# Depthwise convolution split over three engines, modulation rows packed in one PSUM bank

## The chip, the core and the metric

The kernel runs on one core of a Trainium2 chip. The metric is the device time of one execution in microseconds (us). TensorE does the matrix products and writes PSUM; VectorE, ScalarE and GpSimd do elementwise work; the SyncE queue (SP) and GpSimd's queue issue transfers.

## What is computed

The reference is a two-layer backbone over 256 latent and 256 context tokens, D = 1024, fp32. Layer 0 mixes with a Conformer convolution module, layer 1 with windowed attention; each is followed by a routed mixture of 16 experts. The change touches layer 0's convolution and the products of the conditioning vectors (`c` and `c_ctx`) with `w_mod`:

```python
parts = jnp.split(jax.nn.silu(cond) @ w_mod + b_mod, 6, axis=-1)      # for c and for c_ctx, both layers

u = h @ w_pw1 + b_pw1
a, gate = jnp.split(u, 2, axis=-1)
u = a * jax.nn.sigmoid(gate)
u = lax.conv_general_dilated(u, w_dw[:, None, :], padding=[(15, 15)],  # 31 taps, one filter per channel
        feature_group_count=CONV_CH, ...) + b_dw
u = jax.nn.silu(_layernorm(u, ln_g, ln_b))
return u @ w_pw2 + b_pw2
```

## The kernel before

The convolution stage works on eight chunks `m` of 128 channels. A tile holds a chunk's channels on the partitions and 2 x 256 tokens (latent and context) along the row, so it is 128x512. Every engine runs its own instruction stream in order, and semaphores tie the streams together; the order in each stream is written out by hand.

**TensorE**, per chunk `m` (L814 to L829): eight fp32 products for the gate half of chunk m+1 into bank 6 (`pw1_half(m + 1, 1, 6, g_ps)`), then, after VectorE has taken bank 5 (`v_ready`), eight for the value half of chunk m+1 into bank 5 (`a_ps`); then three taps of chunk m as products with a diagonal matrix `dg` (L821, bank 7, `taps_ps`); then the modulation rows (L827): 2048 columns each of five thirds `q` of the two layers' `w_mod`, row slice `m`, four column groups `g` side by side, into bank `q`, accumulated over all eight chunks. The trace counts two instructions for each fp32 product. After the eight chunks TensorE sums the columns for the layer norm (L834), as each chunk's `conv_done` comes.

**ScalarE**, per chunk (L598 to L604): the sigmoid of the gate from bank 6 into `sg`, then the three diagonal matrices `dg`. After the last chunk it copies the five banks of modulation rows to `modb` (L607), and signals `mod_row`.

**VectorE**, per chunk (L1088 to L1110): the gated value into the padded tile `vpad` (L1094), taps 0 to 27 one instruction each (L1100, L1101, L1104), even taps summed in `u`, odd taps in `odd_sum`, then the two sums added (L1106) and TensorE's taps from bank 7 added (L1109, `conv_done`).

**GpSimd** issues transfers: once `mod_row` has come it adds `modb` to rows in HBM (`mod_d`, L483), waits for that to land, loads the scale and shift rows that the later stages want (L476, L489), and clears the dispatch buffer `xs_d` (L495). SP waits for the same rows (`mods_out`) before it asks for expert 1's gate weights.

**SP** loads the slices of `w_mod` (5 MB a chunk, double-buffered): the slice of chunk k is asked for when TensorE has used that of chunk k-2 (`mod_used`), slice 1 when `a_ps` is 2 (L332 to L342). When all are used it asks for `w_pw2` and expert 0.

After the convolution come the layer norm, the product with `w_pw2` (L848), the residual, the second norm and the router, and the experts. GpSimd has no arithmetic in the convolution stage before the change.

## Time and profile before

| | us |
|---|---|
| median of three runs | 1148.7 |
| lowest, highest | 1148.23, 1150.11 |
| the profiled execution's own time | 1147.67 |
| its span | 1146.1 |
| TensorE busy | 923.3 (81%) |
| VectorE busy | 423.8 (37%) |
| ScalarE busy | 192.5 (17%) |
| GpSimd busy | 112.5 (10%) |

The span runs from the first to the last instruction; the profiled execution's own time is 1.6 us longer. The busy shares are means over stages with different limits, so they say little about one stage. The convolution stage runs from 55.98 us, when VectorE makes the first gated value, to 223.9 us, when it adds the last tile.

### The profile page before, as it was taken

The numbers are of one execution on the slowest core, as the hardware profiler recorded it, in microseconds if no ns is written. First come the engines' busy times: TensorE is split into PE (matmuls) and PEld (weight loads), VectorE is DVE, ScalarE is ACT, GpSimd is POOL, SyncE is SP. The second block draws the span as 40 slices with busy tenths as digits, with TensorE's granted clock in tenths as the row PEclk, the third lists the DMA queues.
The fourth block names the chain that finished last, engine by engine and source line by source line (L and its number), as shares of the span: only waits on it lengthen the run. The fifth ranks groups of instructions, "written<-read, shape, count | busy, mean of one in ns | idle before, by whom it ended". The sixth has DMA issues, their size and how long they took to land.

```text
span 1146.1 us, 11522 instructions
## 1 busy us (share of the span) xinstructions
PE 923.3 (81%) x3926; PEld 374.9 (33%) x3927; DVE 423.8 (37%) x862; ACT 192.5 (17%) x398; POOL 112.5 (10%) x191
## 2 busy tenths in 40 slices
PE   3999999679805989999998199898727999788780
PEld 2543343234401323333332044464312333222220
DVE  1299999846431111111111234683331111110113
ACT  3210010142300000000000232584200000000002
POOL 0100000210030111111110400000020111011002
PEclk9899999889857989999999689899858999899895
DMA  9997575596466799858999804503463889999954
GB/s 365 354 375 324 220 297 217 227 412 262 186 264 245 276 422 417 330 182 357 400 421 439 299 31 165 220 2 147 172 250 148 311 338 421 421 422 421 420 242 156
DMA packets 58748, 331.70 MB, mean 289 GB/s; under 512 B 5792, under 2 KB 14032, under 8 KB 29903
## 3 DMA queue, kind: packets, MB, share of 16 engines
q1 hardware_dynamic: 42272, 278.41, 60.3%
q0 software_dynamic: 15920, 52.18, 12.1%
q8 instruction: 28, 0.46, 0.2%
q10 hardware_dynamic: 510, 0.51, 0.1%
q14 instruction: 18, 0.14, 0.0%
HBM read 304.26 MB, written 26.90 MB: 289 GB/s over the span
## 4 chain that ended last, share of the span: by engine, by line
PE 44%; DMA 27%; issue 12%; DVE 10%; ACT 3%; POOL 1%; SPq 1%; DVEq 1%; POOLq 0%; ACTq 0%
DMA W<-in_moe_w_up 21%; PE bank L887 15%; PE bank L848 7%; PE bank L899 7%; PE bank L979 5%; PE bank L749 2%; DMA W<-in_w_mod 2%; DVE odd_sum L1104 2%; DVE P L1104 2%; PE bank L1011 2%; PE bank L1028 2%; PE bank L804 1%; DMA W<-xs_d,slot 1%; ACT W L714 1%; DMA P<-xs_d 1%
## 5 line engine op out<-in xcount | busy, mean ns | idle before, releaser
L887 PE MATMUL bank<-W,P 128*64 128x512 f32 x1280 | 307.1, 635 | 50.7 <-DMA W<-in_moe_w_up 34.3
L887 PEld LDWEIGHTS bank<-W,P 128*64 128x64 f32 x1280 | 94.4, 145 | 234.6 <-issue 229.3
L1232 DVE COPY P<-bank 128x512 f32<-128x512 f32 x42 | 29.1, 692 | 363.5 <-PE bank L749 363.5
L899 PE MATMUL bank<-W,P 128*64 128x512 f32 x640 | 146.2, 598 | 1.1 <-DVE P L1248 1.1
L804 PE MATMUL bank<-W 128*128 128x512 f32 x256 | 113.2, 601 | 1.6 <-DVE W L1085 1.6
L848 PE MATMUL bank<-W,P 128*128 128x512 f32 x192 | 85.4, 607 | 6.6 <-ACT P L621 5.9
L749 PE MATMUL bank<-small,P 128*128 128x128 f32 x248 | 48.7, 307 | 47.0 <-DVE P L1238 43.6
L517 POOL DMA_DIRECT2D xs_d<-E x76 | 40.2, 531 | 467.2 <-ACT E L660 464.3
L1104 DVE SCALAR_TENSOR_TENSOR odd_sum<-vpad,par,odd_sum 128x512 f32<-128x512 f32 x104 | 77.5, 746 | 0.0
L1104 DVE SCALAR_TENSOR_TENSOR P<-vpad,par,P 128x512 f32 x104 | 77.5, 746 | 0.0
L654 ACT ACTIVATE P<-bank 128x256 f32<-128x256 f32 x40 | 15.4, 384 | 331.5 <-PE bank L887 331.4
L804 PEld LDWEIGHTS bank<-W 128*128 128x128 f32 x256 | 48.7, 193 | 65.4 <-issue 65.4
L899 PEld LDWEIGHTS bank<-W,P 128*64 128x64 f32 x640 | 42.8, 136 | 76.0 <-issue 76.0
L749 PEld LDWEIGHTS bank<-small,P 128*128 128x128 f32 x248 | 30.9, 164 | 110.9 <-issue 63.3
L979 PE MATMUL bank<-W,P 128*128 128x512 f32 x128 | 58.2, 614 | 1.7 <-ACT P L582 1.7
L848 PEld LDWEIGHTS bank<-W,P 128*128 128x128 f32 x192 | 37.3, 195 | 54.2 <-issue 51.7
L1248 DVE COPY P<-bank 128x256 f32<-128x256 f32 x40 | 17.0, 425 | 94.7 <-PE bank L749 94.7
L660 ACT ACTIVATE E<-bank 128x512 f32<-128x512 f32 x38 | 22.7, 597 | 145.3 <-PE bank L899 145.3
L1238 DVE COPY P<-P 128x512 f32<-128x512 f32 x44 | 27.3, 621 | 35.1 <-DMA P<-xs_d 35.1
L979 PEld LDWEIGHTS bank<-W,P 128*128 128x128 f32 x128 | 25.0, 198 | 32.4 <-issue 32.4
L827 PE MATMUL bank<-W,cs 128*32 128x512 f32 x288 | 32.6, 595 | 0.0
L756 PE MATMUL bank<-small,W 128*128 128x128 f32 x64 | 9.9, 312 | 28.1 <-ACT W L683 25.3
(226 smaller groups left out, 702.4 us busy)
## 6 DMA issues: line engine op xcount, KB each, us to landing
W<-in_moe_w_gate SPq DMA_DIRECT2D x32, 2048.0 KB, 11.0
W<-in_moe_w_up SPq DMA_DIRECT2D x32, 2048.0 KB, 15.5
W<-in_moe_w_down SPq DMA_DIRECT2D x32, 2048.0 KB, 16.0
W<-in_w_mod SPq DMA_DIRECT2D x16, 2048.0 KB, 11.7
W<-in_w_mod SPq DMA_DIRECT2D x12, 1024.0 KB, 14.9
P<-xs_d POOLq DMA_DIRECT2D x44, 256.0 KB, 7.1
xs_d<-E POOLq DMA_DIRECT2D x76, 128.0 KB, 6.1
xs_d<-zrow POOLq DMA_DIRECT2D x1, 8704.0 KB, 46.5
```

The costliest lines, as they stand in the source:

```text
L517: pool.dma_start(xs_d[bass.ds(at, tile), h * D // g:(h + 1) * D // g], src[h * tile:(h + 1) * tile, 0:D // g]).then_inc(signal, 16)
L749: last = nc.tensor.transpose(dst[:, i * P:(i + 1) * P], src, ident)
L804: last = nc.tensor.matmul(bank[b][:, :], pw1[m // 2][:, j, half, m % 2 * P:(m % 2 + 1) * P], hT0[:, j, :], start=(n == 0), stop=(n == KD - 1))
L827: last = nc.tensor.matmul(bank[q][32 * g:32 * g + 32, :], cs[:, m, :], modk_w[m % 2][q][:, g * HALF:(g + 1) * HALF], start=(m == 0), stop= ...
L848: last = nc.tensor.matmul(bank[2 * t + half][:, :], lhs[:, j, t * P:(t + 1) * P], rhs[:, j, half * HALF:(half + 1) * HALF], start=(j == 0) ...
L887: last = nc.tensor.matmul(bank[0][TILES[l] * h:TILES[l] * (h + 1), 0:2 * F // g].rearrange("p (u f) -> p u f", u=2), xt[:, j, q, :], gu_w[ ...
L899: last = nc.tensor.matmul(bank[2][TILES[l] * h:TILES[l] * (h + 1), 0:D // g], ht[:, j, q, :], d_w[slot][:, n * q + j, h * D // g:(h + 1) * ...
L979: last = nc.tensor.matmul(bank[b][:, :], hT1[:, j, t * P:(t + 1) * P], wqkv[:, j, cols * HALF:(cols + 1) * HALF], start=(j == 0), stop=(j ...
L1011: last = nc.tensor.matmul(bank[6 + m // 4 % 2][HD * hh:HD * (hh + 1), (pair % 4) * P:(pair % 4 + 1) * P], vv[:, k, kv * HD:(kv + 1) * HD], ...
L1104: V_.scalar_tensor_tensor(sums[k % 2], vpad[:, b, :, k:k + SEQ], wdw[:, k, bass.ds(m, 1)], sums[k % 2], ALU.mult, ALU.add).then_inc(conv_o ...
L1232: V_.tensor_copy(XT[l].rearrange("p (j q t) -> p j q t", j=n, q=g), bank[4][:, 0:D // g].rearrange("p (j t q) -> p j q t", j=n, q=g)).then ...
L1238: V_.tensor_copy(Xs[:, 0:D // g].rearrange("p (j c) -> p j c", c=P), X[b][:, 0:D // g].rearrange("p (c j) -> p j c", c=P)).then_inc(x_read ...
```

## The change

Taps 0 to 19 stay on VectorE, now with both partial sums in PSUM (banks 1 and 2 for even chunks, 3 and 4 for odd ones). Taps 20 to 30 become 11 products on ScalarE (`vpad` times a column of `wdw`): the first goes straight to `u[:, m]`, the ten others into three rotating tiles `prod`, and GpSimd adds each to `u[:, m]`. VectorE adds the two PSUM sums of a chunk to `u` after the sixth tap of the next chunk (`finish`). TensorE's three taps, `dg` and bank 7's use in this stage are gone. The five groups of modulation rows no longer have a bank each: the two columns of `cs` that hold the conditioning vectors stand at a different offset of a 32-column window for each `q`, so all five accumulate in different rows of bank 0, and one copy in place of five takes them to `modb`. The transfers that add them to HBM come after all of GpSimd's adds. The loops over chunks are written out in full.

```diff
-PE_TAPS = 3
-DVE_TAPS = TAPS - PE_TAPS
+DVE_TAPS = 20
+PROD_TAPS = TAPS - DVE_TAPS
+PB = 3
...
-        cs = sb("cs", [P, KD, 32])
+        cs = sb("cs", [P, KD, 64])
+        c_cols = [cs[:, k, 30:32] for k in range(KD)]
+        c_wide = [[cs[:, k, 30 - 2 * q:62 - 2 * q] for q in range(5)] for k in range(KD)]
...
-        modb = R[:, 12288:12288 + 5 * HALF].rearrange("p (q n) -> p q n", q=5)
+        modb = R[:, 12288:12288 + HALF]
...
+            for m in range(KD):
+                for i in range(1, PROD_TAPS):
+                    n = m * (PROD_TAPS - 1) + i - 1
+                    pool.wait_ge(prod_ready, m * PROD_TAPS + i + 1)
+                    if n:
+                        pool.wait_ge(prod_added, n)
+                    nc.gpsimd.tensor_tensor(u[:, m, :], u[:, m, :], prod[:, n % PB, :], ALU.add).then_inc(prod_added, 1)
+            pool.wait_ge(prod_added, KD * (PROD_TAPS - 1))
             pool.wait_ge(mods_out, 32)
             pool.wait_ge(mod_row, 2)
             for g in range(4):
-                pool.dma_start(mod_d[1:6, :, g * HALF:(g + 1) * HALF].rearrange("q r n -> r q n"), modb[32 * g:32 * g + 2, :, :], accum_op=ALU.add).then_inc(mods_out, 16)
+                pool.dma_start(mod_d[1:6, :, g * HALF:(g + 1) * HALF].rearrange("q r n -> (q r) n"), modb[32 * g:32 * g + 10, :], accum_op=ALU.add).then_inc(mods_out, 16)
...
+            for m in range(KD):
+                act.wait_ge(g_ps, m + 1)
+                act.wait_ge(v_ready, m + CREDIT)
+                nc.scalar.activation(sg[:, :], bank[6][:, :], ACT.Sigmoid, bias=b1_c[:, 1, m:m + 1]).then_inc(sg_ready, 1)
+                act.wait_ge(v_ready, m + 1 + CREDIT)
+                for i in range(PROD_TAPS):
+                    k, n = DVE_TAPS + i, m * (PROD_TAPS - 1) + i - 1
+                    if i and n >= PB:
+                        act.wait_ge(prod_added, n - PB + 1)
+                    to = prod[:, n % PB, :] if i else u[:, m, :]
+                    nc.scalar.activation(to.rearrange("p (s t) -> p s t", s=2), vpad[:, m % 2, :, k:k + SEQ], ACT.Copy,
+                                         scale=wdw[:, k, m:m + 1]).then_inc(prod_ready, 1)
             act.wait_ge(mod_used, KD)
-            for q in range(5):
-                last = nc.scalar.activation(modb[:, q, :], bank[q][:, :], ACT.Copy)
-            last.then_inc(mod_row, 1)
+            nc.scalar.activation(modb, bank[0][:, :], ACT.Copy).then_inc(mod_row, 1)
...
-                pe.wait_ge(dg_ready, m + 1)
-                if m:
-                    pe.wait_ge(conv_done, m)
-                for i in range(PE_TAPS):
-                    last = nc.tensor.matmul(bank[7][:, :].rearrange("p (s t) -> p s t", s=2), dg[:, m % 2, i * P:(i + 1) * P],
-                                            vpad[:, m % 2, :, DVE_TAPS + i:DVE_TAPS + i + SEQ], start=(i == 0), stop=(i == PE_TAPS - 1))
-                last.then_inc(taps_ps, 1)
                 pe.wait_ge(modk_in[m % 2], 48 * (m // 2 + 1))
                 for q in range(5):
                     for g in range(4):
-                        last = nc.tensor.matmul(bank[q][32 * g:32 * g + 32, :], cs[:, m, :], modk_w[m % 2][q][:, g * HALF:(g + 1) * HALF],
-                                                start=(m == 0), stop=(m == KD - 1))
+                        last = nc.tensor.matmul(bank[0][32 * g:32 * g + 32, :], c_wide[m][q], modk_w[m % 2][q][:, g * HALF:(g + 1) * HALF],
+                                                start=(m == 0 and q == 0), stop=(m == KD - 1 and q == 4))
                 last.then_inc(mod_used, 1)
...
+            sums = [[bank[1 + 2 * b + o][:, :].rearrange("p (s t) -> p s t", s=2) for o in range(2)] for b in range(2)]
+            conv = Order(dve, conv_order)
+
+            def finish(m):
+                even, odd = bank[1 + 2 * (m % 2)][:, :], bank[2 + 2 * (m % 2)][:, :]
+                dve.wait_ge(prod_added, (m + 1) * (PROD_TAPS - 1))
+                dve.wait_ge(conv_order, last_sum[m])
+                conv.step(V_.tensor_tensor(u[:, m, :], even, u[:, m, :], ALU.add))
+                V_.tensor_tensor(u[:, m, :], odd, u[:, m, :], ALU.add).then_inc(conv_done, 1)
+
+            last_sum = []
+            for m in range(KD):
+                b = m % 2
+                dve.wait_ge(a_ps, m + 1)
+                dve.wait_ge(sg_ready, m + 1)
+                if m >= 2:
+                    dve.wait_ge(prod_ready, (m - 1) * PROD_TAPS)
+                    dve.wait_ge(conv_order, last_sum[m - 2])
+                    dve.wait_ge(conv_done, m - 1)
...
+                for k in range(DVE_TAPS):
+                    tap, to = vpad[:, b, :, k:k + SEQ], sums[b][k % 2]
+                    if k == 0:
+                        conv.then(V_.tensor_scalar(to, tap, wdw[:, k, m:m + 1], bdw_c[:, m:m + 1], ALU.mult, ALU.add))
+                    elif k == 1:
+                        conv.then(V_.tensor_scalar(to, tap, wdw[:, k, m:m + 1], None, ALU.mult))
+                    else:
+                        dve.wait_ge(conv_order, done[k - 2])
+                        conv.then(V_.scalar_tensor_tensor(to, tap, wdw[:, k, m:m + 1], to, ALU.mult, ALU.add))
+                    done.append(conv.n)
+                    if k == 5 and m:
+                        finish(m - 1)
+                last_sum.append(conv.n)
+            finish(KD - 1)
```

## Rows read from the trace of the kernel before

**Rows 1.** Chain that ended last, end of the convolution: start, duration, engine, what

```profile
221.30 0.37 issue
221.67 0.76 DVE odd_sum L1104
222.46 0.70 DVE P L1106
223.18 0.70 DVE P L1109
223.92 2.09 PE bank L834 x2
226.03 0.61 ACT W L610
```

**Rows 2.** Busy time by chosen stretch: chunk 0, chunk 6, chunk 7 of the convolution

```profile
core 0: us, PE busy (x) PEld busy (x) DVE busy (x) ACT busy (x) POOL busy (x), PEclk, DMA share, GB/s
55.98:76.81 20.83, 20.83 (x79) 8.33 (x78) 20.30 (x31) 1.56 (x4) 0.00 (x0) 1.00 0.87 354
...
182.43:203.22 20.79, 19.73 (x76) 7.65 (x74) 20.30 (x31) 1.56 (x4) 0.00 (x0) 1.00 0.58 243
203.22:223.92 20.70, 13.48 (x60) 4.83 (x60) 20.30 (x31) 2.56 (x5) 3.72 (x4) 0.93 0.54 204
```

**Rows 3.** Timeline of TensorE: start, duration, line, operation, count, idle before it

```profile
69.36 2.74 PE L821 MATMUL bank<-vpad,dg 128*128 128x512 f32 x6
...
76.47 14.00 PE L804 MATMUL bank<-W 128*128 128x512 f32 x32
90.30 2.74 PE L821 MATMUL bank<-vpad,dg 128*128 128x512 f32 x6
92.97 4.50 PE L827 MATMUL bank<-W,cs 128*32 128x512 f32 x40
...
211.23 6.28 PE L834 MATMUL bank<-P,small 128*128 128x512 f32 x14
223.92 2.08 PE L834 MATMUL bank<-P,small 128*128 128x512 f32 x2 [6.41 <-DVE P L1109]
```

**Rows 4.** Timeline of VectorE, chunk 5, up to the first instruction of chunk 6

```profile
161.11 0.75 DVE L1094 SCALAR_TENSOR_TENSOR vpad<-bank,par,sg 128x512 f32<-128x512 f32 x1
162.13 0.55 DVE L1100 TENSOR_SCALAR P<-vpad,par 128x512 f32 x1 [0.28 <-DVE vpad L1094]
162.60 0.48 DVE L1101 TENSOR_SCALAR odd_sum<-vpad,par 128x512 f32<-128x512 f32 x1
162.99 0.74 DVE L1104 SCALAR_TENSOR_TENSOR P<-vpad,par,P 128x512 f32 x1
163.66 0.74 DVE L1104 SCALAR_TENSOR_TENSOR odd_sum<-vpad,par,odd_sum 128x512 f32<-128x512 f32 x1
...
180.33 0.69 DVE L1106 TENSOR_TENSOR P<-P,odd_sum 128x512 f32 x1
181.06 0.69 DVE L1109 TENSOR_TENSOR P<-P,bank 128x512 f32 x1
182.43 0.75 DVE L1094 SCALAR_TENSOR_TENSOR vpad<-bank,par,sg 128x512 f32<-128x512 f32 x1 [0.69 <-DVE P L1109]
```

**Rows 5.** Groups of GpSimd: out, shape, count, busy, mean ns, idle before

```profile
L446 POOL MEMSET vpad<- 128x1144 f32 x1 | 1.1, 1051 | 0.0
...
L493 POOL MEMSET zrow<- 128x512 f32 x1 | 0.5, 543 | 0.0
```

**Rows 6.** Timeline of GpSimd and VectorE together, layer norm of the convolution

```profile
226.66 4.91 DVE L1115 TENSOR_TENSOR P<-P,W 128x512 f32<-128x512 f32 x8 [2.80 <-ACT W L610]
...
229.96 0.54 POOL L493 MEMSET zrow<- 128x512 f32 x1
...
230.80 1.75 POOL L495 DMA_DIRECT2D xs_d<-zrow  x1 [0.30 <-POOL zrow L493]
```

**Rows 7.** Groups of ScalarE: a 128x512 pass over SBUF, a table load

```profile
L601 ACT ACT_TABLE_LOAD x4 | 5.1, 1283 | 64.6 <-PE bank L804 64.6
...
L616 ACT ACTIVATE W<-P 128x512 f32<-128x512 f32 x4 | 2.5, 630 | 2.8 <-PE bank L838 2.1 <-DVE P L1115 0.8
```

**Rows 8.** Busy time by chosen stretch, for the transfers of the first slices

```profile
68.00:69.50 1.50, 1.50 (x5) 0.70 (x4) 1.50 (x3) 0.00 (x0) 0.00 (x0) 1.00 0.08 33
...
96.00:98.00 2.00, 2.00 (x18) 0.62 (x11) 1.40 (x3) 0.00 (x0) 0.00 (x0) 1.00 0.02 8
```

**Rows 9.** Timeline of SP's queue: transfers issued

```profile
69.56 0.33 SPq L338 DMA_DIRECT2D W<-in_w_mod  x1
```

**Rows 10.** Timeline of GpSimd: the modulation rows to HBM and back

```profile
214.62 3.72 POOL L483 DMA_DIRECT2D mod_d<-W  x4 [171.47 <-ACT W L607]
224.93 0.82 POOL L476 DMA_DIRECT2D mod<-mod_d  x1 [6.58 <-DMA mod_d<-W]
```

**Rows 11.** Group of VectorE: first step of the residual, and what it waited for

```profile
L1137 DVE TENSOR_TENSOR W<-bank,W 128x512 f32<-128x512 f32 x8 | 5.5, 691 | 10.4 <-PE bank L848 10.2
```

**Rows 12.** Busy time by chosen stretch, around the end of the convolution

```profile
216.00:221.00 5.00, 1.51 (x4) 0.38 (x2) 5.00 (x8) 0.00 (x0) 2.35 (x3) 0.98 1.02 385
221.00:226.00 5.00, 2.08 (x2) 0.50 (x2) 2.80 (x5) 0.00 (x0) 1.07 (x2) 0.50 1.05 411
226.00:231.00 5.00, 2.93 (x4) 1.25 (x5) 4.34 (x8) 2.46 (x4) 4.70 (x10) 0.50 1.01 406
```

More of the change, by code:

```diff
@@ L150, in backbone @@
         A1 = sb("A1", [P, 2, 2, KD])
-        zrow = sb("zrow", [P, HALF])
+        zrow = prod[:, 0, :]
         ssq = sb("ssq", [P, NT])
@@ L240, in backbone @@
         xnT_ps, xnT_act, xnT_dve = sem("xnT_ps"), sem("xnT_act"), sem("xnT_dve")
-        dg_ready, taps_ps = sem("dg_ready"), sem("taps_ps")
+        prod_ready, prod_added = sem("prod_ready"), sem("prod_added")
         modk_in = [sem(f"modk_in{i}") for i in range(2)]
@@ L570, in _ @@
             act.wait_ge(cs_zero, 2)
[L571 removed]
+            nc.scalar.activation(cs[:, :, 30:32].rearrange("p j r -> p r j"), cT[:, :, :], ACT.Silu).then_inc(cs_ready, 1)
             for t in range(NT):
@@ L595, in _ @@
                 last.then_inc(hT_act, 1)
-            with act.Fori(0, KD // 2) as mm:
-                for b in range(2):
-                    m = 2 * mm + b
-                    act.wait_ge(g_ps, m + 1)
-                    act.wait_ge(v_ready, m + CREDIT)
-                    nc.scalar.activation(sg[:, :], bank[6][:, :], ACT.Sigmoid, bias=b1_c[:, 1, bass.ds(m, 1)]).then_inc(sg_ready, 1)
-                    for i in range(PE_TAPS):
-                        last = nc.scalar.activation(dg[:, b, i * P:(i + 1) * P], ident, ACT.Copy, scale=wdw[:, DVE_TAPS + i, bass.ds(m, 1)])
-                    last.then_inc(dg_ready, 1)
+            for m in range(KD):
[10 more added lines that the diff above has]
+                                         scale=wdw[:, k, m:m + 1]).then_inc(prod_ready, 1)
             act.wait_ge(mod_used, KD)
-            for q in range(5):
-                last = nc.scalar.activation(modb[:, q, :], bank[q][:, :], ACT.Copy)
-            last.then_inc(mod_row, 1)
+            nc.scalar.activation(modb, bank[0][:, :], ACT.Copy).then_inc(mod_row, 1)
             act.wait_ge(sum_ps, 1)
@@ L771, in _ @@
                 for g in range(4):
-                    last = nc.tensor.matmul(bank[0][32 * g:32 * g + 32, :], cs[:, k, :], mod0_w[k][:, g * HALF:(g + 1) * HALF],
+                    last = nc.tensor.matmul(bank[0][32 * g:32 * g + 32, :], c_wide[k][0], mod0_w[k][:, g * HALF:(g + 1) * HALF],
                                             start=(k == 0), stop=(k == KD - 2))
@@ L791, in _ @@
                     last = nc.tensor.matmul(bank[1 + g][:, 2 * i:2 * i + 2], mod0_w[KD - 1][:, g * HALF + i * P:g * HALF + (i + 1) * P],
-                                            cs[:, KD - 1, 0:2], start=False, stop=(i == 3))
+                                            c_cols[KD - 1], start=False, stop=(i == 3))
             last.then_inc(mod_cols, 1)
@@ L816, in _ @@
                     pw1_half(m + 1, 0, 5, a_ps)
-                pe.wait_ge(dg_ready, m + 1)
-                if m:
-                    pe.wait_ge(conv_done, m)
-                for i in range(PE_TAPS):
-                    last = nc.tensor.matmul(bank[7][:, :].rearrange("p (s t) -> p s t", s=2), dg[:, m % 2, i * P:(i + 1) * P],
-                                            vpad[:, m % 2, :, DVE_TAPS + i:DVE_TAPS + i + SEQ], start=(i == 0), stop=(i == PE_TAPS - 1))
-                last.then_inc(taps_ps, 1)
                 pe.wait_ge(modk_in[m % 2], 48 * (m // 2 + 1))
@@ new lines, in _ @@
+            last_sum = []
[7 more added lines that the diff above has]
+                    dve.wait_ge(conv_done, m - 1)
+                V_.scalar_tensor_tensor(vpad[:, b, :, PAD:PAD + SEQ], bank[5][:, :].rearrange("p (s t) -> p s t", s=2), b1_c[:, 0, m:m + 1],
+                                        sg[:, :].rearrange("p (s t) -> p s t", s=2), ALU.add, ALU.mult).then_inc(v_ready, 1)
+                dve.wait_ge(v_ready, m + 1 + CREDIT)
+                done = []
+                for k in range(DVE_TAPS):
[11 more added lines that the diff above has]
+                last_sum.append(conv.n)
```

29 lines of the change are left out of this document (3 added, 26 removed).

## The prediction

> **What bounds the kernel now.** I read the chain of waits first: from 56 to 224 us it runs along VectorE's taps almost without a break, and leaves it only for TensorE's column sum at 223.92 [rows 1]. Then the convolution stage cut at the starts of VectorE's gated values [rows 2]: VectorE is busy 20.30 of every 20.8 us, but TensorE is busy too, 20.83 of 20.83 us in chunk 0. So two engines are full, and what the change is worth depends on both. TensorE's timeline [rows 3] gives its period: from one group of diagonal taps to the next, 69.36 to 90.30, 20.94 us, without a gap. In it the sixteen products of `w_pw1` take 13.83 (76.47 to 90.30), the three taps 2.67 (90.30 to 92.97) and the modulation rows the rest, 4.44. VectorE's own timeline [rows 4] gives 21.32 for a chunk that ends a loop body (0.69 of idle at the branch) and 20.79 for one that doesn't [rows 2], a mean of 21.05. VectorE is the bound by 0.1 us a chunk, and TensorE stands right behind it. The reader is to see this above all: taking a third of VectorE's work away moves the bound to TensorE.
>
> **The change part by part.** I follow the last gated value, then what comes after it.
>
> *TensorE.* The taps go, and the products and modulation rows stay: 20.94 - 2.67 = 18.27 us a chunk. That five groups accumulate in one bank should cost nothing: the eight products of a half of `w_pw1` also accumulate in one bank, back to back, in the 14.00 us row [rows 3]. The value half of chunk 1 still ends near 69.4, where the first taps begin now. The slice of `w_mod` of chunk 0 has landed by then: DMA is at 0.08 of its rate from 68 to 69.5 [rows 8]; this cover is thin, about 1 us. Slice 1 is asked for at 69.56 as before [rows 9], slice 2 some 2.7 us earlier; both are in by 96 now [rows 8], so a slice takes about 13 us, under 18.27, and slice 1 is wanted at 69.4 + 18.27 = 87.7 while it should be in at 83 or so. So the value half of chunk 7 is ready at 69.4 + 6 x 18.27 = 179.0, and VectorE makes the last gated value at 179.1 in place of 203.2, if nobody else holds it up.
>
> *VectorE.* A chunk costs now 1.02 from the gated value to the first tap, 0.86 for taps 0 and 1, then 26 taps from 162.99 to 180.33, 0.667 each, and two adds of 0.73 [rows 4]. New: 1.02, two first taps, 18 x 0.667 = 12.0, two adds 1.46. No row shows VectorE writing PSUM. The add with a PSUM input takes 0.69 like the add without one [rows 4], so reading costs nothing. For the first two taps I allow from 0.86 (as now) to 1.33 (they lose whatever makes them shorter than the others), and take 1.33. For the others the price of a PSUM destination lies between 0 and the 0.08 us by which an instruction's 0.74 exceeds its spacing of 0.667, should none of it overlap any more; I take 0, as for the input. That makes 15.8 us, and at most 15.8 + 22 x 0.08 = 17.6, both under 18.27. A gain below 0 (a PSUM write quicker than one to SBUF) would change nothing for the same reason, outside the tail. The loop's branch, 0.69 every other chunk, goes too.
>
> The Trainium skill's page "VectorE: DVE Perf Modes", section "The TRN2 errata", gives an instruction with a PSUM source 62 cycles more than one with SBUF sources, which as an estimate is 0.065 us each and 1.4 us a chunk. The equal adds of [rows 4] don't show that; with it a chunk would be 17.2 us, still under TensorE's, and only the tail would be 1.4 us longer.
>
> *ScalarE and GpSimd.* Eleven products at 0.63 or a little less [rows 7] are under 7 us; the spacing is set by GpSimd, since only three product tiles rotate. The trace has no addition on GpSimd. Its fills give the nearest price: 1.051 us for 1144 elements and 0.543 for 512 [rows 5], so 0.80 ns an element, 0.41 us for a stream of 512, and 0.13 fixed. An add moves three streams, two in and one out: at least 0.54 (all at once), at most 0.13 + 3 x 0.41 = 1.36 (one after the other). I take 1.2, near the upper end. Each add also waits for the one before it to be complete; the fill and the instruction that waits for it are 0.30 apart [rows 6]. So 1.5 us an add, from 0.8 to 1.7. Ten make 15.0 a chunk, under 18.27: GpSimd keeps up to 1.8 us an add.
>
> The Trainium skill's "GPSIMD Engine Reference", section "Performance versus the Vector engine", has a GpSimd add at 1.96 times VectorE's. With this trace's 0.69 for the latter that is an estimate of 1.35 us, and the tail would be 1.5 us longer than by my 1.2.
>
> The new order on ScalarE matters: queued behind the eleven products of chunk m is the sigmoid of chunk m+1, for which both VectorE's gated value and TensorE's next gate half wait. The last product waits for seven adds, so it is through about 2.3 + 7 x 1.5 + 0.6 = 13.4 after the gated value; with sigmoid and even a table load of 1.28 [rows 7] it is 15.4, and it is wanted at 18.27. Hidden, with 2.9 us to spare. `finish` of chunk m-1 waits for GpSimd after tap 5: its adds are done 17.3 after the gated value, and wanted some 23 after it.
>
> *The tail.* After the last gated value (179.1) VectorE needs 1.02 + 1.33 + 12.0 and the `finish` of chunk 6, 1.46: 194.9. GpSimd's first add waits for two products: 179.1 + 1.0 + 1.3, so 181.4, and its tenth ends at 196.4. The two last adds come behind it: 197.9. Today the end is 223.9 [rows 2]. **The convolution ends 26.0 us earlier**: 24.1 from TensorE's period (and the branch), 1.9 from the shorter tail.
>
> *Behind it.* GpSimd's transfers of the modulation rows come after its adds now: at 196.4 in place of 214.6, so 1.5 before the end of the convolution where it was 9.3 before it; they are back 10.3 us after their start [rows 10]. The rows for the residual, expert 1's gate weights and the clearing of `xs_d` so start some 8 us later against the rest. Now VectorE waits 10.2 us in all for the product with `w_pw2` in the residuals [rows 11], so a start up to 10 us later is absorbed; if that cover were short, the excess would be paid once. `w_pw2` itself is asked for when TensorE has used the last slice, 179.0 + 2 x 4.44 = 187.9, about 10 us before the end where it was 12.6. Cost of this part: 0.
>
> TensorE's clock: it did the sums of seven chunks by 217.5 and then sat idle for 6.41 us [rows 3]. The granted clock was 0.98 from 216 to 221, and 0.50, the 1.2 GHz level, from 221 to 231 [rows 12], in which the last column sum took 2.08 us, against 0.9 for one of the seven before (6.28 / 7). After the change the seven sums end at 194.2, and the idle time is 3.7 us. If the clock stays up, the last sum is 1.2 us shorter and the first squares' sums perhaps 1.6 together. I count half of 2.8: 1.4, from 0 to 2.8.
>
> The sum: 1147.67 (the profiled execution) - 26.0 - 1.4 = 1120.3. The median is 1.0 above that execution, so **1121 us**.
>
> **The rivals.**
> *A: the forecast, TensorE's period rules.* For it: TensorE without a gap [rows 2, 3]. With adds on GpSimd of 1.2 us in all and the clock kept it is 1118, and with adds at 1.7 us 1123.
> *B: GpSimd rules.* An add with its wait costs over 1.8 us. GpSimd's first add starts at 56.0 + 2.3 = 58.3, so the stage ends at 58.3 + 80 x add + 1.5: at 1.9 us 211.9, so 12.0 gained, and 1137; at 1.8, 1129. For it: nothing in the trace bounds the add but fills; against it: even three streams in turn give 1.7.
> *C: writing PSUM slows VectorE's taps* by more than their 0.08 of overlap. At 0.15 each, 15.8 + 3.3 = 19.1 a chunk, end at 56 + 8 x 19.1 + 1 = 209.8, 14 gained, 1135. Against: the add that reads PSUM.
> *D: slower than before: VectorE and GpSimd can't work on SBUF at the same time.* Each add would then hold up VectorE. A chunk would be 15.8 + 10 x 1.2 = 27.8 us, end 56 + 8 x 27.8 = 278, 54 later: 1203. It decides from a shared time of 5.2 us a chunk on, where a chunk passes 21.0 (half an add each). Against it: the fill at 229.96 lies wholly beside VectorE's eight adds, which keep 4.91 for eight, with 0.54 for the fill, as by its slope [rows 5, 6]; but a fill only writes. The Trainium skill's "SBUF — State Buffer", section "Who interferes with whom", says that a VectorE instruction with at most one SBUF input, outside the two-port modes, doesn't contend with GpSimd. Of the taps the sums are in PSUM now; by that rule D falls.
> *E: the change gives back behind the convolution what it gains.* The later modulation rows are over 10 us late, or slice 0 comes late and TensorE idles: a few us, 1125 to 1130.
>
> **How the numbers follow.** A 0.64, B 0.12, C 0.08, D 0.06, E 0.06, anything else 0.04. The likeliest is A with 1121. Downward all of A's bounds together give 1117, and 2 us for the later stages, 1115. Upward the range takes in A, E and the near half of B (to 1.83 us an add): 1131. Outside are C, D, the rest of B and the other, about 0.2. About 0.2% (2.3 us) is what a measurement of this kernel can tell from no change: faster 0.91 (A, B, C, E and half of the rest), same 0.02, slower 0.07 (D and a little).
>
> **What would show it.** TensorE's timeline: from one modulation group to the next 18.3 us without idle time, the last gated value at 179. VectorE: spacing of the taps 0.66 to 0.75 and an idle time of 1 to 2.5 us before each gated value, released by TensorE. GpSimd: adds of about 1.2 us, spaced 1.5. The last VectorE add ends near 198, waiting for GpSimd. Wrong would be: VectorE never idle before the gated value (C), GpSimd's adds back to back and ScalarE's sigmoid late (B), taps or adds with two durations, long where they overlap (D), a DVE idle time at the residual or a late `w_pw2` (E).

## The result, and the profile after

| | before | after |
|---|---|---|
| median, lowest to highest (us) | 1149.0, 1148.2 to 1150.1 (4 runs) | 1111.1, 1109.4 to 1113.9 (4 runs) |
| ratio, 95% interval | | 0.9688, 0.9665 to 0.9711 |
| profiled execution, its span | 1147.67, 1146.1 | 1113.88, 1112.3 |

The kernel is 3.1% faster. The forecast was 1121 us and the range ended at 1115, so the change was worth 10 us more than the sum said. The profiled execution of the kernel after is the slowest of its four, 2.8 us above their median, and that of the kernel before is 1.3 us below its own, so the profiles show 33.8 us of the 37.9 between the medians.

Busy times of the kernel after, from its page:

```profile
PE 901.8 (81%) x3878; PEld 366.0 (33%) x3879; DVE 384.2 (35%) x798; ACT 239.9 (22%) x455; POOL 214.2 (19%) x271
```

TensorE's timeline after (start, duration, line, operation, count, idle before it), chunks 6 and 7:

```profile
144.15 3.64 PE L831 MATMUL bank<-W,cs 128*32 128x512 f32 x32
...
148.58 14.00 PE L815 MATMUL bank<-W 128*128 128x512 f32 x32
162.51 4.50 PE L831 MATMUL bank<-W,cs 128*32 128x512 f32 x40
...
198.73 1.13 PE L838 MATMUL bank<-P,small 128*128 128x512 f32 x2 [2.87 <-DVE P L1101]
```

This answers to [rows 3]. The three taps between products and modulation rows are gone, the rest keeps its durations, 4.50 for modulation rows that all go to one bank among them, and there is no gap: 162.51 - 144.15 = 18.36 us a chunk.

VectorE's timeline after, one chunk:

```profile
162.62 0.75 DVE L1112 SCALAR_TENSOR_TENSOR vpad<-bank,par,sg 128x512 f32<-128x512 f32 x1 [2.93 <-PE bank L815]
163.41 0.81 DVE L1119 TENSOR_SCALAR bank<-vpad,par 128x512 f32<-128x512 f32 x1
164.13 0.74 DVE L1121 TENSOR_SCALAR bank<-vpad,par 128x512 f32<-128x512 f32 x1
164.78 2.72 DVE L1124 SCALAR_TENSOR_TENSOR bank<-vpad,par,bank 128x512 f32<-128x512 f32 x4
167.41 0.68 DVE L1100 TENSOR_TENSOR P<-bank,P 128x512 f32<-128x512 f32 x1
168.13 0.69 DVE L1101 TENSOR_TENSOR P<-bank,P 128x512 f32<-128x512 f32 x1
168.74 9.31 DVE L1124 SCALAR_TENSOR_TENSOR bank<-vpad,par,bank 128x512 f32<-128x512 f32 x14
180.98 0.75 DVE L1112 SCALAR_TENSOR_TENSOR vpad<-bank,par,sg 128x512 f32<-128x512 f32 x1 [2.93 <-PE bank L815]
```

Against [rows 4]: VectorE now waits 2.93 us in each chunk, and TensorE releases it. Taps in PSUM are spaced as in SBUF, 9.31 us for fourteen. Only the first two, which were 0.55 and 0.48 long, are 0.81 and 0.74, and start 0.72 and 0.65 ahead of what follows. Without its wait a chunk takes VectorE 18.36 - 2.93 = 15.4 us.

GpSimd's timeline after:

```profile
164.82 14.02 POOL L488 TENSOR_TENSOR P<-P,prod 128x512 f32<-128x512 f32 x10 [4.34 <-ACT prod L616]
183.18 14.05 POOL L488 TENSOR_TENSOR P<-P,prod 128x512 f32<-128x512 f32 x10 [4.34 <-ACT prod L616]
197.54 3.38 POOL L493 DMA_DIRECT2D mod_d<-W  x4 [0.31 <-POOL P L488]
```

And the groups of GpSimd, VectorE and ScalarE in this stage after (count, busy, mean ns, idle before and what ended it):

```profile
L488 POOL TENSOR_TENSOR P<-P,prod 128x512 f32<-128x512 f32 x80 | 101.9, 1273 | 52.5 <-ACT prod L616 41.7 <-POOL P L488 0.5
...
L1124 DVE SCALAR_TENSOR_TENSOR bank<-vpad,par,bank 128x512 f32<-128x512 f32 x144 | 96.1, 748 | 0.0
...
L616 ACT ACTIVATE P<-vpad,par 128x512 f32<-128x512 f32 x8 | 5.8, 723 | 43.0 <-DVE vpad L1112 43.0
```

Ten adds take 14.0 us, so 1.42 each with the wait for the one before, and GpSimd idles 4.34 a chunk. The chain of waits goes in this stage along TensorE (L815, L831) up to the last gated value, then through ScalarE's first products and GpSimd's ten adds, and ends in VectorE's last two:

```profile
167.01 13.95 PE bank L815 x32
...
196.00 1.24 POOL P L488
197.26 0.70 DVE P L1100
197.99 0.70 DVE P L1101
```

The convolution ends at 198.7, where it was 223.9. To find the rest of the 33.8 us by which the span is shorter (1146.1 - 1112.3), I cut both traces at GpSimd's first indirect transfer of each dispatch and gather. GpSimd's timeline before, then after:

```profile
327.64 1.03 POOL L505 DMA_INDIRECT xs_d<-W,slot  x1 [95.08 <-DVE slot L1224]
...
641.41 0.99 POOL L548 DMA_INDIRECT W<-xs_d,slot  x1 [5.05 <-DMA xs_d<-P]
...
840.81 0.99 POOL L505 DMA_INDIRECT xs_d<-P,slot  x1 [186.95 <-DVE slot L1224]
...
1124.77 1.00 POOL L548 DMA_INDIRECT W<-xs_d,slot  x1 [4.04 <-DMA xs_d<-P]
```

```profile
302.37 1.05 POOL L515 DMA_INDIRECT xs_d<-W,slot  x1 [88.64 <-DVE slot L1242]
...
615.87 1.01 POOL L558 DMA_INDIRECT W<-xs_d,slot  x1 [4.75 <-issue]
...
812.73 0.99 POOL L515 DMA_INDIRECT xs_d<-P,slot  x1 [184.37 <-DVE slot L1242]
...
1090.85 1.01 POOL L558 DMA_INDIRECT W<-xs_d,slot  x1 [4.19 <-DMA xs_d<-P]
```

| stage, from these rows | before | after | gained |
|---|---|---|---|
| start to layer 0's dispatch | 327.6 | 302.4 | 25.3 |
| layer 0's experts | 313.8 | 313.5 | 0.3 |
| combine, attention, router | 199.4 | 196.9 | 2.5 |
| layer 1's experts | 284.0 | 278.1 | 5.8 |
| end | 21.3 | 21.5 | -0.1 |

Three quarters of the gain come before the first dispatch, where the change is. The other 8.5 us come from stages whose code is the same. Layer 1's experts first. TensorE's timeline at the second group of rows of that stage, before and then after:

```profile
866.87 0.50 PE L749 MATMUL bank<-small,P 128*128 128x128 f32 x2 [1.70 <-DVE P L1246]
873.90 2.83 PE L887 MATMUL bank<-W,P 128*64 128x512 f32 x6 [6.53 <-issue]
```

```profile
838.85 0.51 PE L760 MATMUL bank<-small,P 128*128 128x128 f32 x2 [1.70 <-DVE P L1264]
840.41 4.40 PE L891 MATMUL bank<-W,P 128*64 128x512 f32 x12 [1.06 <-issue]
```

TensorE waits 6.53 us ahead of the same product before and 1.06 after, each time for nothing that the profile shows ("issue"). The difference, 5.5 us, is near the 5.8 us of the stage. A new wait of this kind comes later in the stage after:

```profile
902.79 8.78 PE L891 MATMUL bank<-W,P 128*64 128x512 f32 x32 [2.48 <-issue]
```

Before has none over 0.85 us there. By these waits added up only 3.0 us would be gained, so the length of a stage is not its waits added up. What moved is where that product stands in TensorE's instructions: the change takes away 24 fp32 products, and the page counts 3926 - 3878 = 48 PE and 48 PEld instructions fewer. The transfers at that time say what it may be waiting for. The DMA queues of the kernel before, 866 to 871 us (packets, MB, share of the engines):

```profile
q1 hardware_dynamic: 209, 1.71, 85.3%
q8 instruction: 1, 0.02, 1.3%
```

The next expert's weights (asked for at 864.86 and 865.33) fill the engines, and one packet of instructions is moved beside them. After, the wait is over at 840.41, and from 835.5 to 840.5 us this is the only queue in the view, without a packet of instructions:

```profile
q1 hardware_dynamic: 94, 0.77, 51.9%
```

The page has 28 such packets in the whole span, 0.46 MB, so 16.4 KB each; the view doesn't name the engine that one is for. The theory for the runs below, called F: TensorE comes to the end of the instructions at hand, and their packet queues behind the weights or ahead of them, by the product's position. The rival, G: the changed convolution stage leaves the later stages in another rhythm.

The Trainium skill's page "Perfetto Trace Analysis", section "The 4-stage abstract model", has instructions of 64 bytes; as an estimate a packet of 16.4 KB is then 256 of them.

### The profile page after: what moved, and what is told of

Same layout as the page of the kernel before. It is cut to its first block, busy times and chain, and to the rows that moved or that the text cites. A ratio compares the mean times of both kernels' runs of the same rounds, so it can differ in the third digit from the quotient of the medians.

```text
span 1112.3 us, 11046 instructions
## 1 busy us (share of the span) xinstructions
PE 901.8 (81%) x3878; PEld 366.0 (33%) x3879; DVE 384.2 (35%) x798; ACT 239.9 (22%) x455; POOL 214.2 (19%) x271
## 4 chain that ended last, share of the span: by engine, by line
PE 57%; DMA 27%; DVE 5%; issue 3%; ACT 3%; POOL 2%; SPq 1%; POOLq 0%; ACTq 0%; DVEq 0%
DMA W<-in_moe_w_up 22%; PE bank L891 15%; PE bank L815 10%; PE bank L852 8%; PE bank L903 7%; PE bank L983 5%; PE bank L831 2%; PE bank L760 2%; DMA W<-in_w_mod 2%; PE bank L1015 2%; PE bank L1032 2%; POOL P L488 1%; DMA W<-xs_d,slot 1%; DMA P<-xs_d 1%; ACT W L725 1%
## 5 line engine op out<-in xcount | busy, mean ns | idle before, releaser
L815 PE MATMUL bank<-W 128*128 128x512 f32 x256 | 114.7, 608 | 1.6 <-DVE W L1089 1.6
L488 POOL TENSOR_TENSOR P<-P,prod 128x512 f32<-128x512 f32 x80 | 101.9, 1273 | 52.5 <-ACT prod L616 41.7
L1124 DVE SCALAR_TENSOR_TENSOR bank<-vpad,par,bank 128x512 f32<-128x512 f32 x144 | 96.1, 748 | 0.0
L665 ACT ACTIVATE P<-bank 128x256 f32<-128x256 f32 x40 | 15.4, 384 | 325.1 <-PE bank L891 325.1
L815 PEld LDWEIGHTS bank<-W 128*128 128x128 f32 x256 | 49.1, 194 | 66.5 <-issue 66.5
L616 ACT ACTIVATE prod<-vpad,par 128x512 f32<-128x512 f32 x80 | 56.0, 719 | 34.8 <-POOL P L488 34.8
L515 POOL DMA_INDIRECT xs_d<-P,slot x4 | 3.9, 978 | 185.3 <-DVE slot L1242 184.4
```

The lines of the kernel that those rows point to most:

```text
L488: nc.gpsimd.tensor_tensor(u[:, m, :], u[:, m, :], prod[:, n % PB, :], ALU.add).then_inc(prod_added, 1)
L616: nc.scalar.activation(to.rearrange("p (s t) -> p s t", s=2), vpad[:, m % 2, :, k:k + SEQ], ACT.Copy, scale=wdw[:, k, m:m + 1]).then_inc(p ...
L815: last = nc.tensor.matmul(bank[b][:, :], pw1[m // 2][:, j, half, m % 2 * P:(m % 2 + 1) * P], hT0[:, j, :], start=(n == 0), stop=(n == KD - 1))
L1124: conv.then(V_.scalar_tensor_tensor(to, tap, wdw[:, k, m:m + 1], to, ALU.mult, ALU.add))
```

## The experiments

Ratios are to the kernel before, run between them on the same chip, with 95% intervals. "Layer 1's wait" is the idle time of the row above.

**The two kernels again.** No edit.

> The kernel before, unchanged, for a second trace. In the first trace the last 920 us hold 8.6 us that the changed kernel's trace doesn't: TensorE waits 6.53 us with nothing that the profile names ahead of the second group of expert products of layer 1, where the changed kernel waits 1.06, and it computes three groups at the 1.2 GHz level where the other is at 2.4. Theory T1 (those waits belong to the program's layout in memory, since instruction packets queue behind weights): the wait comes back at the same place, 5 to 7 us. Theory T2 (chance from run to run): it moves by several us or is absent. The convolution ends at 223.9 by both.

> The changed kernel, unchanged, for a second trace and more times. Both theories: 1109 to 1114 us, 36 to 38 us under the kernel before, the convolution's last add ends at 198.7 within 0.3. T1: the wait ahead of the second expert group of layer 1 is 1 to 2 us again. T2: it is anything from 1 to 7.

Before: 1148.0 us, one execution. After: 1112.6 us, ratio 0.9695 (0.9673 to 0.9716). Before and after, the convolution ended at 223.8 and 197.3 us, and layer 1's wait was 6.72 and 1.06. Combine, attention and router took 199.1 and 195.0, layer 1's experts 284.0 and 278.1. So the result and both later gains repeat; the middle one has another size (4.1 for 2.5). Two expectations missed: the convolution ended 1.4 us earlier than in the first profile, where 0.3 was allowed, as it also started earlier (55.60 for 57.16), and the gain was 35.3 us where 36 to 38 was expected.

**Written-out loops alone.**

```diff
-            with act.Fori(0, KD // 2) as mm:
+            for mm in range(KD // 2):
...
-            with dve.Fori(0, KD // 2) as mm:
+            for mm in range(KD // 2):
```

> The kernel before with ScalarE's and VectorE's loops over the chunks written out, nothing else: TensorE's program is unchanged. VectorE loses the 0.69 us at the branch every second chunk and is then bound by TensorE's 20.94: the convolution should end 0.5 to 1 us earlier. T1 in its narrow form (only TensorE's own program sets its waits): 1148 us, less 1. T1 in a wide form (any engine's program moves all of them): another wait of up to 6 us comes or goes, 1142 to 1154. T2: 1148 less 1, with more spread.

1143.7 us, ratio 0.9958 (0.9941 to 0.9974), 4 us where under 1 was expected. The last tile was added at 220.8, 3.1 us earlier, although the first gated value came 1.3 us later (57.31 for 55.98): the stage itself is 4.4 us shorter. VectorE's timeline of this kernel, last chunks:

```profile
179.95 0.75 DVE L1094 SCALAR_TENSOR_TENSOR vpad<-bank,par,sg 128x512 f32<-128x512 f32 x1
180.74 0.55 DVE L1100 TENSOR_SCALAR P<-vpad,par 128x512 f32<-128x512 f32 x1
...
200.39 0.75 DVE L1094 SCALAR_TENSOR_TENSOR vpad<-bank,par,sg 128x512 f32<-128x512 f32 x1
```

and TensorE's:

```profile
161.63 14.00 PE L804 MATMUL bank<-W 128*128 128x512 f32 x32
...
182.57 14.00 PE L804 MATMUL bank<-W 128*128 128x512 f32 x32
196.41 2.74 PE L821 MATMUL bank<-vpad,dg 128*128 128x512 f32 x6
```

VectorE's period is 20.44: besides the branch, 0.23 us ahead of each first tap is gone (0.79 from the gated value, in place of the 1.02 of [rows 4]). TensorE's is still 20.94, without a gap. VectorE can be the quicker one for eight chunks because it started behind: the value half of chunk 1 was ready at 69.4 [rows 3] and taken at 76.8 [rows 2], that of chunk 7 is ready here at 196.4 and taken at 200.4. The expectation left that lag of 7.4 us out. So 3 to 4 us of the stage's gain could be had from the loops alone, but they don't add to the rest, as the changed kernel has VectorE wait in each chunk.

**TensorE's removed instructions put back at the start.** The 24 products run on one column, where TensorE waits for its first input anyway.

```diff
             pe.wait_ge(small_in, 16)
+            for _i in range(24):
+                nc.tensor.matmul(bank[7][:, 0:1], ident, ident[:, 0:1], start=True, stop=True)
```

> The changed kernel with 24 products of one column each put at the start of TensorE's stream, where it waits for inputs anyway, so that its program is about as long as that of the kernel before; they write one unused column of a bank and change no result. They cost nothing where they stand. T1: the waits on TensorE's instructions later on move, and the time goes up by up to 8 us, to 1112 to 1120, with the wait ahead of the second expert group of layer 1 at 5 to 7 us. T2: the same time as the changed kernel within 1 us.

1116.3 us, ratio 0.9747 (0.9721 to 0.9772), above the interval of the kernel after in the same comparison. The wait is back, in TensorE's timeline of this kernel:

```profile
842.21 1.12 PE L893 MATMUL bank<-W,P 128*64 128x512 f32 x2 [6.62 <-issue]
```

Layer 1's experts take 283.9 us, as before. By the count of products every later one stands now where it stood before the change, and the convolution is the changed one (first dispatch at 299.5). TensorE's wait instructions, of which the change removed some too, aren't in this count. F is borne out, and G falls for these 5.8 us.

The transfers agree. From 832 to 843 us this kernel moves one packet of instructions:

```profile
q8 instruction: 1, 0.02, 0.6%
```

The same packet can be looked for in the other traces. In the six traces with the long wait (this one, both of the kernel before, and those of the written-out, the packed and the 40-product kernel) it moves 3.0 to 3.5 us before the wait ends, 3 us or more after TensorE has begun to wait. In the seven traces with the short wait none moves in the 12 us before its end. What the rest of the long wait behind it goes to, no trace shows.

**The sums in SBUF.** Chunks 1 to 7 sum in SBUF; chunk 0 stays in PSUM, since its SBUF space is still in use, and expert 0's weights, which land in that space, are asked for only after the convolution.

```diff
-                    sp.wait_ge(a_ps, KD)
+                    sp.wait_ge(conv_done, KD)
...
-                even, odd = bank[1 + 2 * (m % 2)][:, :], bank[2 + 2 * (m % 2)][:, :]
+                even, odd = part(m, 0), part(m, 1)
...
-                    tap, to = vpad[:, b, :, k:k + SEQ], sums[b][k % 2]
+                    tap, to = vpad[:, b, :, k:k + SEQ], part(m, k % 2).rearrange("p (s t) -> p s t", s=2)
```

> The changed kernel with VectorE's two partial sums in SBUF in place of PSUM for chunks 1 to 7 (chunk 0's stay in PSUM), so that each tap reads two SBUF tiles; expert 0's weights are asked for only when the convolution is done, which lies under 100 us of cover. Theory P (two SBUF inputs of VectorE and a GpSimd add shut each other out, so PSUM is what makes the split work): taps and adds that overlap get longer, a chunk passes 18.36 us, towards 15.8 + 10 x 1.27 = 28, the convolution ends 40 to 75 us later than in the changed kernel: 1150 to 1185. Theory N (they don't; PSUM only costs or saves nothing): 1109 to 1113, the taps 0.66 to 0.67 apart, GpSimd's adds 1.27.

1164.2 us, ratio 1.0156 (1.0119 to 1.0193): 1.6% slower than the kernel before. The groups of this kernel, 70 to 260 us:

```profile
L1125 DVE SCALAR_TENSOR_TENSOR W<-vpad,par,W 128x512 f32<-128x512 f32 x126 | 142.5, 1199 | 0.0
...
L488 POOL TENSOR_TENSOR P<-P,prod 128x512 f32<-128x512 f32 x71 | 107.4, 1513 | 60.8 <-ACT prod L616 51.1 <-POOL P L488 0.5
...
L1101 DVE TENSOR_TENSOR P<-W,P 128x512 f32<-128x512 f32 x7 | 11.2, 1601 | 0.1
```

A tap that reads its sum from SBUF takes 1.20 us in the mean in place of 0.75, an add of two SBUF tiles 1.60 in place of 0.69, and GpSimd's add 1.51 in place of 1.27. The gated values are 25.05 us apart and the convolution ends at 245.2; from there to the first dispatch it is 104.4 us, for 103.7 in the kernel after, so the later request for the weights costs under 1 us. Beside one of GpSimd's adds a single add of VectorE takes 1.75:

```profile
150.80 1.75 DVE L1101 TENSOR_TENSOR P<-W,P 128x512 f32<-128x512 f32 x1
```

ScalarE's products, which also run beside these taps, don't lengthen them: the tap at 170.14 us starts beside one, 0.55 us ahead of GpSimd's first add of that chunk (170.69), and takes 0.75. The two adds of the last chunk, after GpSimd's last, take 0.69 each, with both inputs in SBUF. This is rival D's mechanism, at 25.05 us a chunk where D was priced at 27.8, and the sums in PSUM are what keeps it out. The Trainium skill's page "SBUF — State Buffer", section "Who interferes with whom", says so of instructions with two SBUF inputs; this trace agrees, with 1.20 against 0.75 us.

**All 31 taps on VectorE**, in the kernel before: neither TensorE's taps nor products and adds elsewhere.

```diff
-DVE_TAPS = TAPS - PE_TAPS
+DVE_TAPS = TAPS
...
-                pe.wait_ge(dg_ready, m + 1)
...
-                V_.tensor_tensor(sums[0], sums[0], bank[7][:, :].rearrange("p (s t) -> p s t", s=2), ALU.add).then_inc(conv_done, 1)
```

> The kernel before with all 31 taps on VectorE and none on TensorE, nothing else. VectorE alone is the bound: a chunk costs 21.05 + 3 x 0.667 - 0.73 = 22.3 us, so the convolution ends near 224 + 8 x 1.3 = 234, and TensorE idles some 4 us a chunk. TensorE's program has the length of the changed kernel's. T1 (the wait ahead of layer 1's second expert group goes by TensorE's own program): 1 to 2 us there, so 1148 + 10.5 - 5.5 = 1153. T2 (by time or chance): about 6.6 us, 1158 to 1159.

1152.4 us, ratio 1.0033 (1.0010 to 1.0057). TensorE waits for VectorE here, 1.73 to 3.96 us a chunk from 100 us on:

```profile
190.92 8.83 PE L801 MATMUL bank<-W 128*128 128x512 f32 x16 [3.95 <-DVE vpad L1084]
```

The gated values are 22.06 or, across the loop's branch, 22.57 us apart and the convolution ends at 234.1, 10.2 us later than before, yet the kernel is only 4 us slower: layer 1's wait is 1.06 and its experts take 276.3. The same instructions are gone from TensorE, without the packing, the split or GpSimd's adds, and the later gain comes with them.

**The packing of the modulation rows alone**, in the kernel before.

```diff
-                        last = nc.tensor.matmul(bank[q][32 * g:32 * g + 32, :], cs[:, m, :], modk_w[m % 2][q][:, g * HALF:(g + 1) * HALF],
-                                                start=(m == 0), stop=(m == KD - 1))
+                        last = nc.tensor.matmul(bank[0][32 * g:32 * g + 32, :], c_wide[m][q], modk_w[m % 2][q][:, g * HALF:(g + 1) * HALF],
+                                                start=(m == 0 and q == 0), stop=(m == KD - 1 and q == 4))
```

> The kernel before with the modulation rows packed in one bank and copied once, the convolution as it was (the zero source shares the odd sum's tile and waits for the convolution). TensorE has the same number of instructions. All theories: 20.94 us a chunk on TensorE as before, four copies of 0.6 fewer on ScalarE beside the convolution, so no gain: 1146.5 to 1149, and the second expert group's wait 6 to 7 us. Were packing five accumulations in one bank dearer, the modulation group would be over 4.44 us.

1149.2 us, ratio 1.0007 (0.9989 to 1.0025): no difference. A group of modulation rows takes 4.50 us in one bank as in five. What the packing gives is the four banks that the sums stand in. Layer 1's wait is 6.55: no product is gone, and it stays.

**A shorter period of TensorE.**

```diff
-                for q in range(5):
+                for q in range(3):
```

> The changed kernel with two of the five groups of modulation products left out (thirds 3 and 4, layer 1's), so layer 1 is computed from wrong rows; only the convolution stage is read. Theory E (TensorE's period rules the stage): a chunk takes 18.36 - 1.77 = 16.6 us, VectorE's idle time before the gated value falls from 2.93 to 1.2, and the convolution ends 6 x 1.77 = 10.6 us earlier, at 188. If GpSimd or VectorE ruled, the period would stay at 18.3 or stop at their own 15.3 to 17.

One execution, 1088.9 us. The period is 16.64 us and the convolution ends at 187.1. VectorE's timeline of this kernel:

```profile
169.48 0.75 DVE L1112 SCALAR_TENSOR_TENSOR vpad<-bank,par,sg 128x512 f32<-128x512 f32 x1 [1.21 <-PE bank L815]
```

18.36 - 16.64 = 1.72 us a chunk went, and VectorE's idle time fell by 2.93 - 1.21 = 1.72. So TensorE sets the period, and by VectorE's own busy time it could follow down to 15.4 us a chunk.

**Position again: 64 and 40 products ahead of the first.** They are like those above, on 32 partitions.

```diff
             pe.wait_ge(small_in, 16)
+            for _i in range(64):   # 40 in the second kernel
+                nc.tensor.matmul(bank[7][0:32, 0:1], ident[0:32, 0:32], ident[0:32, 0:1], start=True, stop=True)
```

> The changed kernel with 64 products of one column at the start of TensorE's stream, over 32 rows, in its idle time there; no result changes. The page's instruction queues carry 0.46 MB in 28 packets, 16.4 KB each. Theory T1a (what counts is where the expert code lies within such a packet): by the Trainium skill's page on trace analysis an instruction has 64 bytes, so a packet holds 256; 64 fp32 products are 256 records (two products and two weight loads each), one whole packet, and the wait ahead of layer 1's second expert group is back at 1.1 us, the time at 1109 to 1114. Theory T1b (the longer TensorE's program, the later the code comes): the wait is 6.6 or more, the time 1116 or more. T2 (chance): anything.

> The same with 40 products, 160 records, 0.63 of a packet. T1a: another position, so other waits than with 0, 24 or 64; which, can't be said beforehand: between 1107 and 1119, the sum of TensorE's waits of over 0.9 us without a releaser between 8 and 18 (12 without padding, 14 with 24 products). T1b: 1116 or more. In the convolution stage nothing changes by either.

64: 1113.4 us, ratio 0.9674 (0.9655 to 0.9694). 40: 1116.3, ratio 0.9714 (0.9701 to 0.9728). Each product counts as four instructions, two PE and two PEld. By that count:

| | TensorE instructions against after | layer 1's wait | layer 1's experts |
|---|---|---|---|
| after, both profiles | 0 | 1.06, 1.06 | 278.1, 278.1 |
| after with its sums in SBUF | 0 | 1.06 | 277.8 |
| after with 22 taps on VectorE (below) | 0 | 1.05 | 277.9 |
| after with 24 products | +96 (as before) | 6.62 | 283.9 |
| after with 40 | +160 | 7.14 | 282.5 |
| after with 64 | +256 | 1.13 | 277.9 |
| before, packed, written out | +96 | 6.53, 6.55, 6.56 | 284.0, 284.9, 284.3 |
| all taps on VectorE | 0 | 1.06 | 276.3 |

The wait goes with the position and with nothing else that was varied: over several ways of computing the convolution, and with the stages behind the convolution 47 us later in the kernel with its sums in SBUF, it is short at the same position. 256 instructions further on, one packet of 16.4 KB at 64 bytes, it is short again. Stages with the short wait take 276.3 to 278.1 us here, those with the long one 282.5 to 284.9, and the intervals of the kernels with 64 and 40 products don't overlap. F stands. That a packet's fetch behind weights is what TensorE waits for is supported by this and by the packet in the queue at that time, but the fetch itself was not taken away.

**22 taps on VectorE.**

```diff
-DVE_TAPS = 20
+DVE_TAPS = 22
```

> The changed kernel with 22 taps on VectorE and 9 products (8 adds) in place of 20 and 11. Theory E (TensorE's period rules the stage): VectorE's idle time before a gated value falls from 2.93 to 1.6 and the period stays 18.36. In the tail VectorE's taps end at 197.7 in place of 196.4 and GpSimd is done at 194.4, so the convolution ends at 199.2 in place of 198.7: 1109 to 1114, no difference. Were VectorE the bound, the stage would be 8 x 1.33 = 10.6 us longer, were GpSimd, up to 22 us shorter.

1111.0 us, ratio 0.9658 (0.9638 to 0.9677), the same as the kernel after within what can be told. The period stays at 18.36 and VectorE's idle time shrinks by the two taps, from 2.93 to 1.61:

```profile
179.82 0.75 DVE L1112 SCALAR_TENSOR_TENSOR vpad<-bank,par,sg 128x512 f32<-128x512 f32 x1 [1.61 <-PE bank L815]
```

The split between VectorE and GpSimd is not what limits. The tail is no shorter either: from the last gated value to the end of the convolution (198.1) it is 18.3 us in place of 17.7, as VectorE is now the later of the two there.

**Both layers' positions chosen**, with 22 taps: 40 products at the start, 24 more behind layer 0's experts, which makes 64 for layer 1.

```diff
+            for _i in range(40):
+                nc.tensor.matmul(bank[7][0:32, 0:1], ident[0:32, 0:32], ident[0:32, 0:1], start=True, stop=True)
...
+                for _i in range(24 if l == 0 else 0):
+                    nc.tensor.matmul(bank[7][0:32, 0:1], ident[0:32, 0:32], ident[0:32, 0:1], start=True, stop=True)
```

> A candidate: 22 taps on VectorE and 9 products, with 40 products of one column at the start of TensorE's stream and 24 more behind its last expert product of layer 0, where it waits; no result changes. By T1a layer 0's expert code lies as with 40 (one wait of 6.65 in place of 1.2 + 2.3 + 4.9) and layer 1's as with 64 or none (a wait of 1.1 and one of 2.5 to 3): the sum of the waits is about 10.6 against 12.2, so up to 2 us under the changed kernel: 1107 to 1112. By T1b or T2 the waits of layer 1 are 6 to 7 and the time 1112 to 1118.

1115.0 us, ratio 0.9705 (0.9689 to 0.9722): not what was expected. TensorE's waits came where they should (6.82 in layer 0, 1.12 and 2.71 in layer 1) and their sum is the lowest of all, 10.7 against 12.2 us in the kernel after. But layer 0's experts take 315.4 us in place of 313.5, and layer 1's 280.4 in place of 278.1. In layer 0 TensorE waits for weights behind its long wait, as the chain of waits of this kernel has it:

```profile
362.66 19.25 DMA W<-in_moe_w_up
```

That doesn't explain the loss: the kernel with 40 products has the same long wait there (6.65) and the same wait for weights behind it (18.78 us in its chain), and its layer 0 takes 310.7 us, the shortest of all. So the cause of the candidate's slower experts isn't shown. What is shown is that the sum of TensorE's waits doesn't price them. No version tried is faster than the kernel after by more than can be told.

## Why the prediction missed

*What held.* TensorE's period: 18.27 forecast, 18.36 measured, and it is the bound, as VectorE's 2.93 us of waiting and the run with shorter modulation groups show. The last gated value was forecast at 179.1 and came at 180.98. Of the 1.9 us, the period is 6 x 0.09 = 0.5; the rest is a later start, in this execution alone in part: the value half of chunk 1 ended at 70.7 and not 69.4, and in the second profile the convolution ended 1.4 us earlier. Sums in PSUM cost VectorE nothing but on the first two taps, which take 0.72 and 0.65 us to the next start, 1.37 together, where 1.33 was forecast. GpSimd's add: 1.2 forecast, 1.27 measured; its spacing 1.5 forecast, 1.42 measured. The product on ScalarE takes 0.72, not the 0.63 taken from the row of another pass; it decides nothing. The tail from gated value to end was forecast at 18.8 and is 17.7. So the end of the convolution was forecast at 197.9 and is 198.7, a gain of 25.2 us (26.5 in the second pair) for 26.0. Modulation rows that come later cost nothing, as forecast. The first step of the residual in VectorE's groups after:

```profile
L1155 DVE TENSOR_TENSOR W<-bank,W 128x512 f32<-128x512 f32 x8 | 5.5, 690 | 6.9 <-PE bank L852 6.8
```

The 10.2 us that VectorE waited there for TensorE [rows 11] shrank to 6.8 and did not run out. From the end of the convolution to layer 0's dispatch both kernels take 103.7 us.

*What was mis-sized.* The clock term, 1.4 us. The last column sum takes 1.13 us in place of 2.08, but right behind it the granted clock is 0.50, the 1.2 GHz level. Windows of the kernel after:

```profile
195.00:201.00 6.00, 1.99 (x5) 0.33 (x3) 3.26 (x6) 0.60 (x1) 5.47 (x6) 0.90 1.02 418
201.00:206.00 5.00, 4.07 (x5) 1.80 (x6) 4.43 (x8) 2.05 (x4) 0.00 (x0) 0.50 1.04 408
```

The first of the squares' sums stays at 2.07 us, and from the end of the convolution to the first product with `w_pw2` it is 18.93 us where it was 19.25: 0.3 gained. Even the shorter column sum isn't certain: it takes 1.35 us in the second profile, and 1.97 in the kernel with 64 products, after the same pause of 2.9 us.

*The step that failed.* The part "Behind it", with its cost of 0, and for the later stages only the 2 us by which the range was widened downwards. The later stages gave 8.5 us. That part followed the transfers and left out what TensorE's missing instructions move. Layer 1's experts gave 5.8 us; by the runs with added products, and by the kernel with all taps on VectorE, that is where the layer's code stands in TensorE's instructions. Had the sum known it, it would have been 1120.3 - 5.8 = 1114.5 for the profiled execution, which took 1113.9. That the two are so near is in part luck: the 1.9 us that the sum gave too many to the convolution and the clock, and the 2.5 us between the layers that it didn't have, nearly cancel, and the median lies 2.8 us under that execution. The first thing to look at was there before the change: a wait of 6.53 us ended by "issue" ahead of a product whose inputs were all in.

*What stays open.* The 2.5 to 4.1 us between the layers. TensorE's clock differs there. A window of the kernel before, 95 us behind layer 0's gather, and one of the second profile of the kernel after, 93 us behind it:

```profile
736.00:742.00 6.00, 5.88 (x34) 3.06 (x34) 3.48 (x13) 3.64 (x10) 0.00 (x0) 0.69 0.68 285
```

```profile
707.00:713.00 6.00, 5.77 (x56) 4.02 (x56) 5.72 (x22) 4.57 (x14) 0.00 (x0) 1.00 0.66 273
```

The granted clock is 0.69 in one and 1.00 in the other. The length goes with it in every kernel whose layer 1 is whole. In the two windows of 6 us from 88 to 100 us behind the gather it is 0.60 to 0.83 in ten traces, and the stretch takes 198.8 to 199.7 us; in the first profile of the kernel after it is 0.87 and 0.84, and 196.9 us; in the second and in the last candidate it stays at 1.00, and the stretch takes 195.0 and 195.3. In the second profile TensorE gets from its first row of L1002 at 698.84 to the second of L1015 at 710.41 us in 11.6 us; the same rows before, 727.90 to 741.99, are 14.1 us apart, so 2.5 of the 4.1 us are there. But what keeps the clock up isn't found: with 64 products or 22 taps the stretch took 198.9 us, as before, at times that can't be told from the kernel after, so it goes with no edit that was tried. Nor is it found why layer 0's experts take between 310.7 and 315.4 us in these kernels.

## What to carry to other kernels

Where two engines are full side by side, price a change by the second one: half of VectorE's relief was to be had here before TensorE stood in the way (21.05 to 18.36 us a chunk, where VectorE alone would reach 15.4), and the period read off TensorE's timeline gave the end of the stage to 1 us. Count in how far behind the other the slower engine started. Then look at the long waits that end in "issue" far behind the change, since instructions that are removed or added can move them; test that with harmless instructions at the start of the engine's stream before a gain or a loss is put down to the change's idea. Keep one operand of VectorE in PSUM where GpSimd works on SBUF at the same time.

## What had not been expected of the hardware

A shift of 96 TensorE instructions moved the same wait between 1.06 and 6.6 us, and a shift of 256 left it at 1.1; a packet of instructions moved 3.0 to 3.5 us before the end of each long wait, and before none of the short ones. VectorE's tap with two SBUF inputs went from 0.75 to 1.20 us in the mean, and a plain add from 0.69 to as much as 1.75, beside GpSimd's adds, and theirs from 1.27 to 1.51, so both pay. Four rounds of a loop over two chunks, with offsets from a register, cost VectorE 4.4 us of its stage against the written-out form: besides the 0.69 us of idle time at the branch, 0.23 us ahead of each chunk's first tap.
